# First FFN's down projection in two passes: the own token tile beside the up projection, the other tiles after it with own-token projections between them

### What does this kernel compute?

```python
x = layer_norm(ALPHA * x + 0.5 * swiglu_ffn(x, ffn1_w_in, ffn1_w_down), ln1_g, ln1_b)
proj = x @ w_in                       # c_q, c_kv, k_pe, fq, fk, fv, f_logit, mq, gates
# MLA, forgetting attention and attention into 256 memory tokens: o_mla, o_fox, o_mem
merged = g0 * (o_mla @ w_br_mla) + g1 * (o_fox @ w_br_fox) + g2 * (o_mem @ w_br_mem)
x = layer_norm(ALPHA * x + merged @ w_out, ln2_g, ln2_b)
x = layer_norm(ALPHA * x + 0.5 * swiglu_ffn(x, ffn2_w_in, ffn2_w_down), ln3_g, ln3_b)
# swiglu_ffn: (silu(a) * b) @ w_down with a, b = split(x @ w_in); 512 tokens, D 1024, FF 2816
```

### What was edited?

The down projection's blocks are read twice. In the first pass (dA) the own tile's part of chunk f - 2 follows the up projection of chunk f; its sums use two banks of their own. In the second pass (dB) the other three tiles follow, and between its blocks stand the transposes of tile 0, the query projections and two of the three gates, which leave `STEPS`. The buffers that hold loaded blocks and the order of loads are laid out anew. In the diff the last loop over `OWN_STEPS` is TensorE's, the one before it ScalarE's; the norms of tiles 1 to 3 are VectorE's and follow its own steps.

```diff
+OWN_STEPS = ["dB1", "dB2", "turn0", "dB3", "cq", "dB4", "mq", "cqF", "dB5", "mqF", "fq", "ssq", "dB6", "fqF", "uq",
+             "dB7", "uqF", "g0_0", "dB8", "g0_1", "dB9", "g1_0", "dB10", "g1_1"]
+OWN_STEPS += [f"dB{f}" for f in range(11, NF - RING)]
+STEPS = ["ckv0", "ckv1", "kf", "ssk", "L0", "fk0", "T0", "L1", "uK0", "uK1", "V0", "T1", "uK2", "uK3", "V1", "uV0", "uV1",
...
+LAG = 2
+for _f in range(NF):
+    use(f"up{_f}", [B["up1"] + 2 * _f, B["up1"] + 2 * _f + 1])
+    if _f >= LAG:
+        use(f"dA{_f - LAG}", [B["dn1"] + _f - LAG])
+use("dB0", [B["dn1"]])
...
             places = named("s", 6) + named("r", 4)
-            if n < B["cq"] or n >= E_FREE:
+            if n < SMALL or n >= E_FREE:
                 places += named("e", 6)
+            elif n < USED["ckv0"]:
+                places += named("e", 4)
...
+            sp.wait_ge(w_used, last_of("up21") + 1)
+            for t in range(1, NT):
+                sp.dma_start(X[t][:], x[t * P:(t + 1) * P, :]).then_inc(xt_in[t], 16)
...
+            for st in OWN_STEPS:
                 bank = BANK.get(st)
+                if st[:2] == "dB":
+                    f = int(st[2:])
+                    hidden_part(f + RING - 1)
+                    highs_through(USED[f"dB{f + RING - 1}"])
...
+            for t in range(1, NT):
+                norm(t)
...
+            def own_tile_block(f):
+                n = USED[f"dA{f}"]
+                pe.wait_ge(ha_lo, f + 1)
+                wait_low(pe, n)
+                for i, (hp, w) in enumerate(passes((ahi, alo), parts_of(n))):
+                    for half in range(2):
+                        ins = mm(ps[:, TILE_BANK[0] + half, :], hp[:, f % RING, :], w[:, half * NB:(half + 1) * NB],
+                                 start=f == 0 and i == 0, stop=f == NF - 1 and i == 2)
+                ins.then_inc(w_used, 1)
...
                 for ab in range(2):
-                    feature_block(B["up1"] + 2 * f + ab, 2 * (f % 2) + ab, (xhi, xlo))
+                    feature_block(USED[f"up{f}"] + ab, ps[:, 2 * (f % 2) + ab, :], (xhi, xlo))
+                if f >= LAG:
+                    own_tile_block(f - LAG)
...
+            other_tiles_block(0)
+            for f in range(NF - LAG, NF):
+                own_tile_block(f)
+            pe.wait_ge(c_in, 16)
+            for st in OWN_STEPS:
...
+                if st[:2] == "dB":
+                    other_tiles_block(int(st[2:]))
+                elif st == "turn0":
+                    turn_tile(0)
```

More of the change, by code:

```diff
@@ L98, in blocks_of, with use @@
     return range(B[name], B[name] + COUNT[name])
+USED, FROM, USES = {}, [], {}
+def use(name, blocks):
+    USED[name], USES[name] = len(FROM), len(blocks)
+    FROM.extend(blocks)
+LAG = 2
[4 more added lines that the diff above has]
+use("dB0", [B["dn1"]])
+for _f in range(NF - LAG, NF):
+    use(f"dA{_f}", [B["dn1"] + _f])
+for _s in OWN_STEPS + [f"dB{_f}" for _f in range(NF - RING, NF)] + ["mk", "mv"] + STEPS + ["out"]:
+    if _s[:2] == "dB":
+        use(_s, [B["dn1"] + int(_s[2:])])
+    elif _s in B:
+        use(_s, list(blocks_of(_s)))
@@ L101, in last_of, with uses_of @@
+for _j in range(len(UP2_CHUNKS)):
+    for _ab in "ab":
+        use(f"{_ab}{_j}", list(blocks_of(f"{_ab}{_j}")))
+use("dn2", list(blocks_of("dn2")))
+LOADS = len(FROM)
+def uses_of(name):
+    return range(USED[name], USED[name] + USES[name])
 def last_of(name):
-    return B[name] + COUNT[name] - 1
+    return USED[name] + USES[name] - 1
 WIDTH = {}
 for _name, _width in (("cq", 2 * QL), ("uq", HEADS * QK_MLA), ("a2", 2 * UP2_CHUNKS[2]), ("b2", 2 * UP2_CHUNKS[2])):
-    for _n in blocks_of(_name):
+    for _n in uses_of(_name):
@@ L108 @@
         WIDTH[_n] = _width
[L110 to L124, removed]
@@ L125, with groups_of @@
-BANK = {g: (i + 2) % 4 for i, g in enumerate(GROUPS)}
+SPLIT = [n for name in USED for n in uses_of(name)
+         if name in ("mk", "mv", "uK0", "kf") or name[:3] in ("ckv", "fv_") or name[:2] in ("up", "dA", "dB", "fk")]
+assert SPLIT == sorted(SPLIT)
+def groups_of(steps):
+    found = []
+    for st in steps:
+        if st[0] in "LTVdt":
+            continue
+        if st[:3] == "fv_":
+            found += [f"fv{t}" for t in range(NT)] if st == "fv_0" else []
+        elif st[0] == "g":
+            found += [st[:2]] if st[-1] == "0" else []
+        else:
+            found.append(st)
+    return found
@@ L126 @@
+OWN_GROUPS = groups_of(OWN_STEPS)
+LATE_GROUPS = groups_of(STEPS) + ["out"] + [f"{ab}{j}" for j in range(len(UP2_CHUNKS)) for ab in "ab"] + ["dn2"]
+GROUPS = OWN_GROUPS + LATE_GROUPS
+BANK = {g: 4 + i % 2 for i, g in enumerate(OWN_GROUPS)} | {g: i % 4 for i, g in enumerate(LATE_GROUPS)}
+BEFORE = {g: OWN_GROUPS[i - 2] for i, g in enumerate(OWN_GROUPS) if i >= 2}
+BEFORE |= {g: LATE_GROUPS[i - 4] for i, g in enumerate(LATE_GROUPS) if i >= 4}
 BY_VECTOR = {g for g in GROUPS if g in ("cqF", "fv3") or g[:2] in ("uV", "br") or g[0] in "gb"}
+TILE_BANK = (4, 6, 0, 2)
@@ L198, in layer_program @@
         xlo = at("xlo", [P, KD, S], F32R, 96)
-        hhi = at("hhi", [P, RING, S], F32R, 112)
-        hlo = at("hlo", [P, RING, S], F32R, 120)
+        ahi = at("hidden_own_tile_hi", [P, RING, P], F32R, 112)
+        alo = at("hidden_own_tile_lo", [P, RING, P], F32R, 114)
+        hhi = at("hhi", [P, RING, S - P], F32R, 116)
+        hlo = at("hlo", [P, RING, S - P], F32R, 122)
         silu = at("silu", [P, 2, S], F32, 128)
-        X = at("X", [P, NT, D], F32, 80)
-        own = X[:, 0, 0:NB]
+        X = [at(f"X{t}", [P, D], F32, (132, 84, 88, 92)[t]) for t in range(NT)]
+        own = X[0][:, 0:NB]
         res = at("res", [P, 2, D], F32, 96)
-        memstage = at("memstage", [P, KD, M], F32, 96)
-        lng = at("lng", [P, D], F32, 104)
-        lnb = at("lnb", [P, D], F32, 108)
+        memstage = at("memstage", [P, KD, M], F32, 40)
+        lng = at("lng", [P, D], F32, 144)
+        lnb = at("lnb", [P, D], F32, 140)
         merged = at("merged", [P, NB], F32, 82)
@@ L281, in layer_program @@
         raw_at |= {f"x{i}": 48 + 4 * i for i in range(8)} | {f"a{i}": 84 + 4 * i for i in range(6)}
-        raw_at |= {f"m{i}": 114 + 4 * i for i in range(2)} | {f"v{i}": 122 + 4 * i for i in range(2)}
+        raw_at |= {f"m{i}": 114 + 4 * i for i in range(2)} | {"v0": 122}
         RAW = {k: at(f"raw_{k}", [P, 1024], F32, o) for k, o in raw_at.items()}
@@ L324, in layer_program @@
         raw_place, raw_before, raw_lap = {}, {}, {}
-        for n in range(BLOCKS):
+        for n in range(LOADS):
             raw_place[n], raw_before[n] = oldest(raw_places(n), raw_place,
-                                                 lambda c: again.get(c[0], 0) if n >= B["uK0"] else 0)
+                                                 lambda c: again.get(c[0], 0) if n >= USED["fk1"] else 0)
             raw_lap[n] = sum(raw_place[m] == raw_place[n] for m in range(FIRST, n + 1))
@@ L330, in layer_program @@
         for n in SPLIT:
-            hi_place[n], hi_before[n] = oldest(range(4 if n < B["cq"] else 2), hi_place, lambda c: 0)
+            hi_place[n], hi_before[n] = oldest(range(4 if n < USED["fk2"] else 2), hi_place, lambda c: 0)
         ps = ctx.enter_context(nc.psum_tensor("ps", [P, 8, NB], F32))
@@ L366, in layer_program @@
         n3_v, n3_mean, n3_sd = sem("n3_v"), sem("n3_mean"), sem("n3_sd")
-        low_by_pool = {n: n < B["cq"] for n in SPLIT}
+        low_by_pool = {n: n < USED["fk1"] for n in SPLIT}
         lows = {n: sum(low_by_pool[m] == low_by_pool[n] for m in SPLIT[FIRST:] if m <= n) for n in SPLIT[FIRST:]}
@@ L430, in load @@
             def load(n):
[L431 to L436, removed]
+                if n == V_FREE + 4:
+                    sp.wait_ge(w_used, last_of("dB21") + 1)
+                elif n == Q_FREE + 4:
+                    sp.wait_ge(w_used, USED["fk2"])
                 elif n == E_FREE:
@@ L468, in _ @@
             sp.dma_start(seen[0:HEADS, :], seen_in.partition_broadcast(HEADS)).then_inc(tab_in, 16)
-            for n in range(9, 60):
+            for n in range(9, 12):
                 load(n)
[L472 to L475, removed]
+            sp.dma_start(X[0][:], x[0:P, :]).then_inc(xt_in[0], 16)
+            for n in range(12, USED["up16"]):
+                load(n)
+            sp.wait_ge(tab_s, 3)
             sp.dma_start(lng[:], ln1_g.partition_broadcast(P)).then_inc(ln1_in, 16)
             sp.dma_start(lnb[:], ln1_b.partition_broadcast(P)).then_inc(ln1_in, 16)
-            for n in range(60, BLOCKS):
+            for n in range(USED["up16"], USED["cq"] + 2):
+                load(n)
+            sp.wait_ge(w_used, last_of("up21") + 1)
+            for t in range(1, NT):
+                sp.dma_start(X[t][:], x[t * P:(t + 1) * P, :]).then_inc(xt_in[t], 16)
+            for n in range(USED["cq"] + 2, USED["dB9"]):
+                load(n)
+            sp.wait_ge(hs_lo, 8)
+            sp.dma_start(memstage[:], memT.rearrange("(k p) n -> p k n", p=P)).then_inc(mem_in, 16)
```

(167 more changed lines are left out.)

262 lines of the change are left out of this document (91 added, 171 removed), and 3 rows, old and new, of the table STEPS.

### Where does the old version spend its time?

One profiled execution on the slowest core, in us unless ns is written; L12 is line 12 of the kernel. 1 busy time (PEld: TensorE's weight loads), 2 busy tenths in 40 slices (PEclk: granted clock), 3 DMA queues, 4 the chain that ended last, 5 costly groups with the idle time before them and its releaser, 6 DMA issues.

```text
span 640.1 us, 8059 instructions; the slowest of 8 cores (627.8 to 640.1 us)
## 1 busy us (share of the span) xinstructions
PE 615.5 (96%) x2923; PEld 442.8 (69%) x2923; DVE 151.2 (24%) x218; ACT 182.3 (28%) x265; POOL 184.4 (29%) x95
## 2 busy tenths in 40 slices
PE   4899999999999999999999989999999999799995
PEld 3788888888888888888888779665557774333331
DVE  3100000320000003112111584136643333200001
ACT  4522222223222224224222152336443332010010
POOL 0643444444444444344444186000200000100000
PEclk9999999999999999999999999999999999978887
DMA  7993222323323222952220045998899988999990
GB/s 221 305 325 117 97 93 97 98 99 99 99 99 99 99 98 76 276 207 94 91 78 1 2 134 155 307 340 272 231 322 349 335 277 258 310 336 329 335 326 28
DMA packets 37205, 120.28 MB, mean 188 GB/s; under 512 B 4912, under 2 KB 7104, under 8 KB 37168
## 3 DMA queue, kind: packets, MB, share of 16 engines
q1 hardware_dynamic: 36144, 117.25, 56.7%
q0 software_dynamic: 944, 2.40, 1.8%
q10 hardware_dynamic: 80, 0.13, 0.1%
HBM read 118.96 MB, written 0.26 MB: 186 GB/s over the span
## 4 chain that ended last, share of the span: by engine, by line
PE 91%; DVE 2%; DMA 2%; SPq 1%; issue 1%; ACT 1%; POOL 1%; DVEq 0%; ACTq 0%; POOLq 0%
PE ps L1070 43%; PE ps L1122 17%; PE ps L1088 17%; PE ps L1270 3%; PE ps L1172 2%; DMA raw_s<-weights 2%; PE ps L1098 2%; PE ps L1298 1%; PE ps L1247 1%; PE ps L1255 1%; PE ps L1308 1%; POOL wlo_s L490 1%; PE ps L1339 1%; SPq L456 1%; SPq L458 1%
## 5 line engine op out<-in xcount | busy, mean ns | idle before, releaser
L1070 PE MATMUL ps<-xhi,whi 128*128 128x512 f32 x352 | 138.2, 393 | 10.2 <-DVE wlo_s L792 6.9
L1070 PE MATMUL ps<-xlo,whi 128*128 128x512 f32 x352 | 137.7, 391 | 0.0
L490 POOL TENSOR_TENSOR wlo_s<-raw_s,whi 128x1024 fp32r<-128x1024 f32 x28 | 67.7, 2428 | 98.3 <-ACT whi L529 98.3
L1070 PEld LDWEIGHTS ps<-xhi,whi 128*128 128x128 f32 x352 | 66.6, 189 | 25.3 <-issue 11.4
L490 POOL TENSOR_TENSOR wlo_e<-raw_e,whi 128x1024 fp32r<-128x1024 f32 x24 | 57.4, 2393 | 72.8 <-ACT whi L529 72.8
L1070 PEld LDWEIGHTS ps<-xlo,whi 128*128 128x128 f32 x352 | 66.7, 189 | 13.6
L839 DVE SCALAR_TENSOR_TENSOR h<-silu,ps 128x512 f32<-128x512 f32 x22 | 15.1, 687 | 204.0 <-PE ps L1070 200.5
L490 POOL TENSOR_TENSOR wlo_r<-raw_r,whi 128x1024 fp32r<-128x1024 f32 x20 | 49.0, 2454 | 48.9 <-ACT whi L529 48.9
L1070 PE MATMUL ps<-xhi,wlo_s 128*128 128x512 f32 x144 | 56.7, 394 | 0.0
L1122 PE MATMUL ps<-whi,hhi 128*128 128x512 f32 x176 | 54.5, 391 | 0.3 <-POOL wlo_s L490 0.3
L1122 PE MATMUL ps<-whi,hlo 128*128 128x512 f32 x176 | 54.2, 389 | 0.0
(11 more groups left out here) (288 smaller groups left out, 831.7 us busy)
## 6 DMA issues: line engine op xcount, KB each, us to landing
raw_s<-weights SPq DMA_DIRECT2D x62, 512.0 KB, 11.0
raw_r<-weights SPq DMA_DIRECT2D x40, 512.0 KB, 7.7
raw_e<-weights SPq DMA_DIRECT2D x38, 512.0 KB, 10.9
raw_a<-weights SPq DMA_DIRECT2D x23, 512.0 KB, 17.8
raw_q<-weights SPq DMA_DIRECT2D x11, 512.0 KB, 14.8
raw_x<-weights SPq DMA_DIRECT2D x8, 512.0 KB, 7.9
raw_x<-weights SPq DMA_DIRECT2D x8, 384.0 KB, 15.7
raw_m<-weights SPq DMA_DIRECT2D x5, 512.0 KB, 15.5
```

What stands on the lines that cost most here:

```text
L490: nc.gpsimd.tensor_tensor(parts_of(n)[1][:], RAW[raw_place[n]][:], parts_of(n)[0][:].bitcast(F32), ALU.subtract).then_inc(w_lo_pool, 1)
L1070: ins = mm(ps[:, bank, 0:width], weights_of(w, P)[:, k, :], xp[:, k, :], start=k == 0 and i == 0, stop=k == KD - 1 and i == 2)
```

### How fast was the old version?

| | before |
|---|---|
| median of 3 runs | 638.26 us (638.08 to 660.88) |
| profiled execution, span of its slowest core | 640.1 us (cores: 627.8 to 640.1) |
| TensorE busy | 615.5 us (96%) |
| ScalarE, VectorE, GpSimd busy | 182.3, 151.2, 184.4 us |
| DMA | 120.28 MB, mean 188 GB/s |
| granted TensorE clock, mean of a core | 0.969 to 0.992 |

### What did the forecast say?

The prediction took TensorE to set the time where the change acts. From 638.3 us it took off 3 us for the hole behind the down projection and added 1 us of stalls: 636 us, range 627 to 646.

### Did it help?

The kernel now needs 5.6% more time.

The changed kernel takes 674.48 us (673.20 to 675.98, 4 runs) against 638.93 us: a ratio of 1.056 (95% interval 1.0539 to 1.0581). It is slower by about 36 us, outside the predicted range. Ratios leave out executions in which some cores ran at a lower granted clock and the kernel took over 1.5% longer, such as one of the kernel before, of 660.88 us.

A forecast was written before the change was run, and what follows sets the result against it.

The forecast's parts named there:

- What the change did not alter: TensorE's work: the down projection keeps its 528 matmuls, and 31 own-token weight blocks move forward at 3.58 us for four.
- I estimate 1 us of stalls there: From after the up projection to the last own block, 77 us: loads nearly keep up at 282 GB/s, costing 1 us.
- The prediction's own way to a slower end: At four or five query steps ScalarE waits for late down blocks, some 3 us each; the kernel takes 648 us.
- the later stretches lose 16 MB of loads: After the last own block, 16 MB fewer loads; TensorE did not wait for them there, so no gain.
- Its other way: The second FFN runs at full clock instead of the expected 0.81, and the kernel takes 626 us.
- The 3 us to be won: Behind the down projection: normalising the first tile early nearly removes TensorE's wait for tiles and the slow clock, 3 us.

### Why was the prediction wrong?

**What the change did not alter was read rightly.** The forecast counted the same matmuls at the same price, and that held: TensorE's busy time went from 615.5 to 619.7 us, and four own-token weight blocks still take 3.58 us. Of the 32.8 us between the two profiled spans, 28.6 are time in which TensorE does nothing.

**The step that failed first: "I estimate 1 us of stalls there".** The prediction saw that ScalarE must split a down block three steps ahead before it empties a query bank, compared bytes with bandwidth (282 GB/s needed, 331 seen) and concluded that loads would keep up. The mechanism was right and its size was not. It is the main cause of the measured outcome, the largest that a run isolates: with ScalarE splitting one step ahead, and every load as it was, the ratio fell from 1.056 to 1.0325, 15 us of the 36 (18 us by medians). The mean rate did not bound the stalls, because the block that ScalarE waits for is the 11th to 15th in TensorE's order, there are 14 places (the prediction counted 15), and a load behind a full ring or a closed queue is issued late however fast it then runs. One such stand cost ScalarE 11.32 us and TensorE 8.1 us, and the mean granted clock was 0.74 in the stretch around and behind it. The eight cores agree: two waited 1.9 and 2.0 us for this copy, had a clock of 1.00 from 300 to 320 us and ended at 658 us; six waited 6.8 to 10.4 us, had 0.74 there and ended at 666 to 673 us.

Loading earlier alone did not cure it: with the tiles of `x` moved back in the queue, which had stood empty for 29 us, the kernel stayed at 1.0586. There TensorE still waited 7.4 us for ScalarE's copies, and 4.3 us more for one VectorE instruction that had grown from 1.28 to 6.81 us. The prediction's own way to a slower end (four or five stands of 3 us, 648 us) named the mechanism and priced it at 12 us; its sum took 1 us of that.

**The step that failed second: the later stretches lose 16 MB of loads, "but there TensorE did not wait for them, so nothing is gained".** It did not ask whether something is lost. Own-token blocks pass through the buffers early, and what remains between them and attention uses few blocks. The loads ran at 123 GB/s from 413 to 500 us, where the kernel before moved 288 GB/s from 397 to 457; from 405 to 500 us the queue of loads waited 66 us for a place to come free. In the second FFN TensorE then waited 10.6 us for blocks. With half of the second FFN's loads left out the changed kernel falls from 1.056 to 1.036, 13 us (16 by medians), and from 1.0325 to 1.015, 11 us, where ScalarE was mended too. The kernel before falls to 0.9911 by the same cut, 6 us, so this cause costs the change a net 5 to 10 us. That the slow stretch before it is what starves the second FFN is read from the trace; no run has filled that stretch. Both cures together gave 1.015; the first of them then is worth 13 us.

That TensorE did not wait for the second FFN's loads was itself true only at the low clock: in the profile of the kernel before, core 0 ran it at 1.00 and waited 4.8 us for loads, core 3 ran it at 0.81 and waited for none.

**The clock.** The prediction expected 0.81 in the second FFN. It was 1.00 there from 600 us on, so the changed kernel lost this much less: the first 24 blocks took 22.77 us in place of 26.05. This was luck as far as the forecast goes, not a mechanism that it had. Its other way, a second FFN at full clock for 626 us, was priced too low: beside the experiments the kernel before kept a mean clock of 0.985 or more on every core and took 635 to 636 us, and needed half of those loads left out to come to 629.73 us.

**The 3 us to be won did not come.** TensorE's wait for a normalised tile is 3.1 us where it was 2.3. Waits for probabilities rose from 0.3 to 7.7 us. A likely reason is that own-token blocks had stood between the logits and the transposes of the probabilities and had covered VectorE's 3.35 us reciprocal and what follows it. It is not shown: with one gate's blocks moved back to that stretch, these waits were 6.5 us where they had been 6.4, and the chain that TensorE waited for now stood behind ScalarE, which waited 4.33 us for a block of keys and values.

**What stays open.** With half the second FFN's loads left out of both kernels, and ScalarE's order mended, the change still costs 0.024, some 15 us. The traces show where much of it lies. On the slowest cores (640.8 and 627.2 us) TensorE's listed waits are 27.4 us against 17.9; 6.4 against 0.2 us of them are for probabilities, and the mean granted clock from 460 to 500 us, around and behind these waits, is 0.91, where the kernel before has 1.00. No run has shown the cause: one gate moved back gave 0.0054, within the uncertainty, and a run in which ScalarE also split the key blocks later was made on another chip, fell to a clock of 0.81 and cannot be compared.

### What carries over to other kernels?

When an engine works in program order for two purposes, preparing blocks ahead and emptying results, count the look-ahead in blocks of the ring, not in steps. If new blocks are interleaved, the same number of steps reaches to the end of the ring or past it, and a result that is ready waits behind a load that has not been issued yet. Moving loads from a full stretch to an idle one is no gain if the stretch that they leave has no places to fetch ahead into; look at what the loads do between the two. And a stretch that waits for no load may only be slow enough to hide them: read it on a core that ran it at the higher clock before calling its loads free.

### What did the runs show of the hardware?

The granted clock of the second FFN did not follow from the kernel alone. In the profile of the kernel before it was 0.81 to 0.82 on cores 2 to 7 from 570 to 620 us. From 560 to 600 us core 3 had TensorE busy 40 of 40 us at 0.81 with loads at 331 GB/s; core 1 was as busy, with loads at 340 GB/s, and had 1.00. Beside the experiments the same kernel had a mean clock of 0.985 or more on all eight cores. The clock was 1.00 on all eight cores of the changed kernel from 605 to 640 us, where TensorE waited in between, and from 570 to 610 us on all eight of the kernel before with half of the second FFN's loads left out. The changed kernel with half of these loads, ScalarE one step ahead, one gate moved back and the key blocks split later ran at 0.81 from about 420 us on six cores, but on another chip, where the kernel before had about 0.97 on six or eight cores.

0.81 is neither of the clock's two levels, 1.2 and 2.4 GHz, but lies between them and holds for tens of microseconds. The Trainium skill's page "TensorE: Matmul & The Clock Gate" (section "Seeing it yourself") tells of a third state, a peak-current limit that takes a whole die to 13/16 (81.2%). The level agrees with the 0.81; "a whole die" does not, since cores 0 and 1 of the kernel before ran the second FFN at 1.00, but for its first microseconds, beside cores 2 and 3 at 0.81. What sets it off here, no run tells. So two times are comparable only when the clocks beside them are.

One VectorE instruction, the last step on the own tile (two inputs of 128x1024 float32), took longer where GpSimd worked. It took 1.28 us on six cores of the changed kernel, where GpSimd split no block before its last 0.3 us; 4.52 us on cores 3 and 4, where one whole split lies within it; and 6.81 us on all cores with the tiles of `x` loaded later, where two splits in a row lie within it. It ended 1.1 us after the last of these splits each time (297.11 and 298.21 us, 294.59 and 295.68 us on core 3 of either run). That GpSimd holds it is read from these coincidences; no run separated the two.
